# Key and value products of head pair i interleaved with the prompt attention of head pair i-1, and the samples' value projection in four column tiles

### Which function is being tuned?

```python
w_r = w_ukv.reshape(512, 16, 256); w_uk, w_uv = w_r[..., :128], w_r[..., 128:]
# prompt (256 tokens): keys and values of each head are built from the latent ckv
k_nope = einsum('bsc,chn->bshn', ckv, w_uk);  v = einsum('bsc,chv->bshv', ckv, w_uv)
s = (q_nope @ k_nope + q_pe @ kpe) * MLA_SCALE            # per block of 128 queries
o = softmax(where(causal, s, -inf)) @ v
# samples: queries go into the latent space, attend to 8 pages of 128 cached latents and the 4 new ones
q_lat = einsum('bthn,chn->bhtc', q_nope, w_uk)
acc = softmax(q_lat @ [pages, ckv_new] + q_rot @ [kpe pages, kpe_new]) @ [pages, ckv_new]
o = einsum('bhtc,chv->bthv', acc, w_uv)
mix = o.reshape(B, L, 2048) @ w_o
```

### What was edited?

- The key stage and the prompt stage become one stage written out in ten steps. In step i TensorE turns the key weights of pair i, makes the output products of pair i-2, the scores of pair i-1, keys, values and latent queries of pair i, and the transposes of the probabilities of pair i-1. ACT and DVE get the same order.
- Key weights are turned over with 8 transposes of the unsplit `W` in place of 16 products with `identr`.
- The staging copies `qs2`, `qp2`, `vs2` are gone; `kno` and `vt` have two buffers. The outputs go to `att` in f32, and are halved to `Ah` and `Al` in groups of four heads beside the value projection.
- The value projection takes `accT` (32 columns) as weights and 128 columns of `wov` as moving data, in four column tiles; its output then goes through four transposes.
- SP loads the pages of pair 0 between pieces of `w_ukv`, those of pair 1 when the last value products are done, two pieces of `w_o` after pair 3's pages.

```diff
@@ sync_program
+    sp.wait_ge(m.l_pg, 16)
+    for i in range(8):
+        if i >= 4:
+            sp.wait_ge(m.kv_t, i - 3)
+        load(S_UKV, i, 0, wk[:, :, 512 * i:512 * i + 512], lambda x: x.rearrange("p (k n) -> p k n", k=4))
+        if i == 3:
+            sp.wait_ge(m.slot_used, S_KPE + 2)
+            cache_pages(sp, m, a, 0, range(0, 4))
+        if i == 5:
+            cache_pages(sp, m, a, 0, range(4, 8))
...
-    cache_pages(sp, m, a)
+    sp.wait_ge(m.slot_used, S_WO)
+    cache_pages(sp, m, a, 1, range(NPG))
...
     sp.wait_ge(m.spv_mm, 3)
+    for k in range(4):
+        sp.dma_start(m.wov[:, k, :].rearrange("p (h n) -> p h n", h=HM), wk4[:, k, :, 1, :]).then_inc(m.l_ov, 16)
@@ tensor_program
+    def keys_w(i):
...
+        pe.wait_ge(m.w_full[j], split_value(S_UKV, i, 0))
+        if i:
+            pe.wait_ge(m.kv_tc, i)
+        for h in range(2):
+            for k in range(4):
+                last = tr(ps[:, h, 128 * k:128 * k + 128], w[:, k, h, 0, :], 128)
+        last.then_inc(m.kv_t, 1)
+
+    def keys_values(i):
...
+        pe.wait_ge(m.split_done, S_UKV + i + 1)
+        if i:
+            pe.wait_ge(m.kv_ev, i)
...
+        last.then_inc(m.kv_q, 1)
+
+    def p_scores(i):
+
+        pe.wait_ge(m.kv_ev, i + 1)
         for u in range(2):
-            qp, kp = m.qp2[64 * u:64 * u + 64, :], m.kpe[64 * u:64 * u + 64, :]
+            qp, kp = m.qp[64 * u:64 * u + 64, i, :], m.kpe[64 * u:64 * u + 64, :]
             for c0, at, n in ((0, 0, 128), (128, 128, 256)):
...
+    def p_probs(i):
+
         for u in range(2):
-            pe.wait_ge(m.pa_p, 2 * t + (u + 1))
+            pe.wait_ge(m.pa_p, 2 * i + u + 1)
...
+    def p_values(i):
+
+        if i:
+            pe.wait_ge(m.patt_out, i)
         for u in range(2):
...
+            pe.wait_ge(m.pa_tc, 2 * i + u + 1)
...
+    for i in range(HM // 2 + 2):
+        if i < HM // 2:
+            keys_w(i)
+        if i >= 2:
+            p_values(i - 2)
+        if 1 <= i <= HM // 2:
+            p_scores(i - 1)
+        if i < HM // 2:
+            keys_values(i)
...
+        if 1 <= i <= HM // 2:
+            p_probs(i - 1)
...
-            last = mm(ps[:, 4, NS * h:NS * h + NS], m.W[:, j, 128 * h:128 * h + 128], m.accT[:, i, h, :],
-                      i == 0 and h == 0, i == 3 and h == HM - 1)
...
+    pe.wait_ge(m.l_ov, 64)
+    for k in range(4):
+        for g in range(4):
+            for c in range(4):
+                h = 4 * g + c
+                last = mm(ps[32 * c:32 * c + 32, 4, 128 * g:128 * g + 128], m.accT[:, k, h, :],
+                          m.wov[:, k, 128 * h:128 * h + 128], k == 0 and g == 0, k == 3 and g == 3)
+    last.then_inc(m.ov_mm, 1)
+    pe.wait_ge(m.sv_done, 1)
+    for g in range(4):
+        last = tr(ps[:, 5, 128 * g:128 * g + 128], m.acc[:, 128 * g:128 * g + 128], 128)
+    last.then_inc(m.ov_tr, 1)
+    pe.wait_ge(m.attl_done, 5)
@@ scalar_program
+    for i in range(HM // 2 + 2):
+        if i < HM // 2:
+            act.wait_ge(m.kv_t, i + 1)
+            A(m.wukT[:], ps[:, 0:2, :], ACT.Copy).then_inc(m.kv_tc, 1)
+        if 1 <= i < HM // 2 - 1:
+            split(S_UKV, i + 1, 0)
+        if i >= 2:
+            act.wait_ge(m.pa_o, i - 1)
+            A(m.att[:, 2 * i - 4:2 * i - 2, 0:SEQ], ps[:, 7, :].rearrange("p (h n) -> p h n", h=2), ACT.Copy
+              ).then_inc(m.patt_out, 1)
+        if 1 <= i <= HM // 2:
+            for u in range(2):
+                act.wait_ge(m.pa_m, 2 * i - 1 + u)
...
+    for g in range(4):
+        A(m.Ah[:, 4 * g:4 * g + 4, 0:SEQ], m.att[:, 4 * g:4 * g + 4, 0:SEQ], ACT.Copy).then_inc(m.atth_done, 1)
+        if g == 1:
+            act.wait_ge(m.ov_mm, BASE["ov_mm"] + 1)
+            A(m.acc[:], ps[:, 4, :], ACT.Copy).then_inc(m.sv_done, 1)
+    act.wait_ge(m.ov_tr, BASE["ov_tr"] + 1)
+    A(m.Ah[:, :, SEQ:NT], ps[:, 5, :].rearrange("p (h t) -> p h t", h=HM), ACT.Copy).then_inc(m.atth_done, 1)
+    split(S_WO, 0, 0)
+    split(S_WO, 1, 0)
@@ vector_program
+    for i in range(HM // 2 + 1):
+        if 1 <= i < HM // 2 - 1:
+            split(S_UKV, i + 1, 0)
+        if i:
+            for u in range(2):
+                dve.wait_ge(m.pa_s, 2 * i - 1 + u)
+                own.after(TT(m.sc2[:, u, :], ps[:, 5 + u, 0:384], cm3, ADD))
...
+        if i < HM // 2:
+            dve.wait_ge(m.kv_k, i + 1)
+            V.tensor_copy(m.kno[:, i % 2], ps[:, 2, :].rearrange("p (h n) -> p h n", h=2))
+        if i:
+            for u in range(2):
+                dve.wait_ge(m.pa_e, 2 * i - 1 + u)
...
+        if i < HM // 2:
+            dve.wait_ge(m.slot_used, S_UKV + i + 1)
+            V.tensor_copy(m.vt[:, i % 2], ps[:, 3, :].rearrange("p (c n) -> p c n", c=2))
...
+            last.then_inc(m.kv_ev, 1)
```

More of the change, by code:

```diff
@@ L67 @@
 S_UKV = S_UQ + 8
-S_OV = S_UKV + 8
-S_WO = S_OV + 4
+S_WO = S_UKV + 8
 S_FFN1 = S_WO + 16
@@ L460, in k16 @@
             turn(t)
-        with sp.Fori(first, count) as t:
+        with sp.Fori(abs(first), count) as t:
             turn(t)
@@ L610, in sync_program, with out_w @@
     wk4 = a["w_ukv"][0].rearrange("(k p) (h g n) -> p k h g n", p=128, h=HM, g=2)
-    cache_pages(sp, m, a)
+    sp.wait_ge(m.slot_used, S_WO)
+    cache_pages(sp, m, a, 1, range(NPG))
+    wo = a["w_o_c"][0]
+    wov = wo.rearrange("(k p) n -> p k n", p=128)
+    def out_w(i):
+        if ring(S_WO, i) == 3:
+            sp.wait_ge(m.sa_tk, 8)
+        load(S_WO, i, 0, wov[:, 8 * (i % 2):8 * (i % 2) + 8, 256 * (i // 2):256 * (i // 2) + 256])
+    sp.wait_ge(m.spv_mm, 1)
+    cache_pages(sp, m, a, 2, range(NPG))
+    sp.wait_ge(m.spv_mm, 2)
+    cache_pages(sp, m, a, 3, range(NPG))
+    first = [i for i in range(4) if ring(S_WO, i) != 3]
+    for i in first[:2]:
+        out_w(i)
     sp.wait_ge(m.spv_mm, 3)
+    for k in range(4):
+        sp.dma_start(m.wov[:, k, :].rearrange("p (h n) -> p h n", h=HM), wk4[:, k, :, 1, :]).then_inc(m.l_ov, 16)
     for i in range(4):
-        load(S_OV, i, 0, wk4[:, i, :, 1, :], lambda x: x.rearrange("p (h n) -> p h n", h=HM))
-    k16(S_WO, a["w_o_c"][0], 0, 4)
+        if i not in first[:2]:
+            out_w(i)
+    k16(S_WO, wo, 0, 4, first=-1)
     mlp_and_inputs(1, S_FFN1, S_PLE1, S_GATE1)
@@ L623, in sync_program, with cache_pages @@
         sp.wait_ge(s, 16 * n)
-def cache_pages(sp, m, a):
+def cache_pages(sp, m, a, p, pages):
     ck, kp = a["cache_ckv"][0], a["cache_kpe"][0]
[L629 to L647, removed]
+    for n in pages:
+        full = m.cache_full[2 * (p % 2) + n // 4]
+        for x in range(2):
+            at = (2 * p + x) * NPG + n
+            page = sp.value_load(m.pgs[0:1, at:at + 1], min_val=0, max_val=ck.shape[0] - 1)
+            sp.dma_start(m.CK[2 * (p % 2) + x][:, n, :], ck[ds(page, 1), :, :].rearrange("g p n -> (g p) n")
+                         ).then_inc(full, 16)
+            sp.dma_start(m.KP[p % 2][:, n, ROPE * x:ROPE * x + ROPE],
+                         kp[ds(page, 1), :, :].rearrange("g p n -> (g p) n")).then_inc(full, 16)
 def tensor_program(pe, m):
     mm, tr = pe_matmul(m), pe_transpose(m)
-    pe.sem_inc(m.pa_o, 1)
     ps = m.ps
@@ L1000, in tensor_program @@
     pe.wait_ge(m.ckl_done, BASE["ckl_done"] + 1)
[L1001 to L1032, removed]
@@ new lines, in keys_values @@
+    def keys_values(i):
+        j = ring(S_UKV, i) % 2
+        wh = m.Wh[:, j, :].rearrange("p (k h g n) -> p k h g n", k=4, h=2, g=2)
+        wl = m.Wl[:, j, :].rearrange("p (k h g n) -> p k h g n", k=4, h=2, g=2)
+        pe.wait_ge(m.split_done, S_UKV + i + 1)
+        if i:
+            pe.wait_ge(m.kv_ev, i)
+        for h in range(2):
+            for k in range(4):
+                last = products(ps[:, 2, 256 * h:256 * h + 256], wh[:, k, h, 0, :], wl[:, k, h, 0, :],
+                                m.ckh[:, k, 0:SEQ], m.ckl[:, k, 0:SEQ], k == 0, k == 3)
+        last.then_inc(m.kv_k, 1)
+        for c in range(2):
+            o = ps[:, 3, 256 * c:256 * c + 256]
+            for k in range(4):
+                xh, xl = m.ckh[:, k, 128 * c:128 * c + 128], m.ckl[:, k, 128 * c:128 * c + 128]
+                mm(o, xh, wh[:, k, :, 1, :], k == 0, False)
+                mm(o, xh, wl[:, k, :, 1, :], False, False)
+                last = mm(o, xl, wh[:, k, :, 1, :], False, k == 3)
+        last.then_inc(m.slot_used, 1)
+        pe.wait_ge(m.kv_tc, i + 1)
+        for h in range(2):
+            for k in range(4):
+                last = mm(ps[:, 4, 128 * h + 32 * k:128 * h + 32 * k + 32], m.wukT[:, h, 128 * k:128 * k + 128],
+                          m.qn[:, 2 * i + h, SEQ:NT], True, True)
+        last.then_inc(m.kv_q, 1)
```

195 lines of the change are left out of this document (71 added, 124 removed).

### What did one profiled run look like?

How to read it: one execution, slowest core, us unless ns; L and a number is a source line. 1 busy time by engine, 2 the same in 40 slices (tenths; PEclk the granted TensorE clock), 3 DMA queues, 4 the chain that set the end, 5 groups by cost and what they waited for, 6 DMA issues and landing times.

```text
span 3482.4 us, 53627 instructions
## 1 busy us (share of the span) xinstructions
PE 3155.1 (91%) x21930; PEld 2972.3 (85%) x21930; DVE 1625.7 (47%) x1736; ACT 1116.8 (32%) x1072; POOL 134.5 (4%) x147
## 2 busy tenths in 40 slices
PE   4999739979999999999898696789999999999987
PEld 4999627759999999999898694448999999999987
DVE  4664345555544444444455632332544444444444
ACT  2333421113333333333343223322333333334333
POOL 2000000001000000000010000000100000000002
PEclk9999856769999999999999885797999999999998
DMA  4545300114455555555444311254455555555442
GB/s 129 157 136 164 103 13 26 40 49 148 147 167 165 162 167 165 161 168 165 137 157 122 109 32 54 55 158 133 153 164 169 161 165 168 160 165 168 160 137 81
DMA packets 454681, 456.23 MB, mean 131 GB/s; under 512 B 22218, under 2 KB 440075, under 8 KB 453982
## 3 DMA queue, kind: packets, MB, share of 16 engines
q1 hardware_dynamic: 454608, 455.23, 42.3%
HBM read 446.97 MB, written 8.22 MB: 131 GB/s over the span
## 4 chain that ended last, share of the span: by engine, by line
PE 84%; DVE 8%; ACT 4%; issue 3%; DMA 1%; SPq 0%; POOL 0%; ACTq 0%; DVEq 0%; POOLq 0%
PE ps L1193 82%; PE ps L1200 2%; ACT Wh L1223 2%; DVE Wl L1546 1%; DVE acc L1643 1%; DVE Al L1569 0%; DVE TT L1819 0%; DMA W<-in_w_in_a 0%; SPq L465 0%; ACT sc L1466 0%; DMA gw<-in_lru_wi 0%; DVE S L1842 0%; DVE hT L1573 0%; POOL ssacc L2105 0%; DVE ckT L2033 0%
## 5 line engine op out<-in xcount | busy, mean ns | idle before, releaser
L1546 DVE TENSOR_TENSOR Wl<-W,Wh 128x2048 fp32r<-128x2048 f32 (+2 forms) x408 | 910.2, 2233 | 1126.0 <-ACT Wh L1223 1100.5
L1223 ACT ACTIVATE Wh<-W 128x2048 fp32r<-128x2048 f32 (+2 forms) x408 | 758.0, 1860 | 1237.6 <-PE ps L1193 1218.1
L1193 PE MATMUL ps<-Ah,Wh 128*128 128x288 f32 x3344 | 994.8, 297 | 35.1 <-DVE Wl L1546 28.1
L1193 PE MATMUL ps<-Ah,Wl 128*128 128x288 f32 x3344 | 990.3, 296 | 0.0
L1193 PE MATMUL ps<-Al,Wh 128*128 128x288 f32 x3344 | 989.6, 296 | 0.0
L1193 PE MATMUL ps<-Bh,Wh 128*128 128x288 f32 x2704 | 802.0, 297 | 11.5 <-DVE Bl L1860 10.3
L1193 PE MATMUL ps<-Bh,Wl 128*128 128x288 f32 x2704 | 800.0, 296 | 0.0
L1193 PE MATMUL ps<-Bl,Wh 128*128 128x288 f32 x2704 | 799.7, 296 | 0.0
L1193 PEld LDWEIGHTS ps<-Ah,Wh 128*128 128x128 f32 x3344 | 630.7, 189 | 40.0 <-DVE Wl L1546 29.6
L1193 PEld LDWEIGHTS ps<-Al,Wh 128*128 128x128 f32 x3344 | 630.4, 189 | 0.5
L1193 PEld LDWEIGHTS ps<-Ah,Wl 128*128 128x128 f32 x3344 | 630.5, 189 | 0.3
(11 more groups left out here) (385 smaller groups left out, 2540.4 us busy)
## 6 DMA issues: line engine op xcount, KB each, us to landing
W<-in_w_up SPq DMA_DIRECT2D x128, 1024.0 KB, 5.5
W<-in_w_down SPq DMA_DIRECT2D x128, 1024.0 KB, 5.4
W<-in_w_in_a SPq DMA_DIRECT2D x48, 1024.0 KB, 5.4
W<-in_w_ple_gate SPq DMA_DIRECT2D x32, 1024.0 KB, 5.3
W<-in_w_out_a SPq DMA_DIRECT2D x16, 1024.0 KB, 5.4
CK<-in_cache_ckv SPq DMA_DIRECT2D x64, 256.0 KB, 2.6
W<-in_w_o_c SPq DMA_DIRECT2D x16, 1024.0 KB, 5.4
W<-in_w_ukv SPq DMA_DIRECT2D x12, 1024.0 KB, 6.1
```

What stands on the lines that cost most here:

```text
L1193: return m.nc.tensor.matmul(out, w, x, start=start, stop=stop)
L1223: last = A(x, w, ACT.Copy)
L1546: last = TT(low, w, f(high), SUB)
```

### How long did it take before?

| | us |
|---|---|
| median of 3 runs | 3490.63 (3486.29 to 3497.63) |
| the profiled execution | 3484.17 |
| its span | 3482.4 |
| key stage and prompt stage, 1997.27 to 2229.47 | 232.2 |
| paged stage, 2229.47 to 2361.25 | 131.8 |
| value projection to first product of `w_o`, 2361.25 to 2392.03 | 30.8 |

### Faster or slower?

The kernel now needs 3.6% less time.

The changed kernel took 3367.55 us (median of four runs, 3352.72 to 3367.92) against 3489.41 for the kernel before (3486.29 to 3497.63): a ratio of 0.9637, 95% interval 0.9606 to 0.9668. The forecast was 3371. The profiled execution took 3352.72, with a span of 3350.9.

What follows compares the result with a forecast made beforehand. TensorE's waits and its time at 1.2 GHz were taken to bound the kernel; 102.8 us from the joined stage plus 16.6 from the projection, off 3484.2, gave 3364.8, or 3371 as a median; range 3354 to 3402.

Steps and rivals of the forecast that it cites:

- 119.4: Total saving forecast: 102.8 us in the joined stage plus 16.6 in the value projection with its handover.
- A pair at 14.46 us: Joined stage: TensorE's work for one head pair at 2.4 GHz, 14.46 us, 115.7 for eight.
- The slow clock, 3.7 + 4.7: Joined stage: time lost at 1.2 GHz, 3.7 us in the first pair and 4.7 in the others.
- the 129.4: Joined stage's forecast time, 113.5 + 7.5 + 3.7 + 4.7 = 129.4 us, against 232.2 before.
- The cover, 0.2 us worked out: Joined stage: softmax and key copy end at 13.4 us, before TensorE asks for the probabilities at 13.56.
- First rival, the queues: Joined stage: in-order queues make TensorE wait out each softmax, 23 us more, total 3394; chance 0.13.
- The clock as a rival: Joined stage: clock stays at 1.2 GHz, stage 234.5 us, total 3480, no measurable change; chance 0.03.
- The projection, 6.5: Value projection: 128 records in four column tiles take 6.5 us, in place of 25.2.
- the lower bound of 5.3: Value projection: 0.041 us a record, from narrow records in two tiles, taken as the price of an issue, gives 5.3.
- The handover: After the value projection: copies and splits on ACT and DVE grow from 5.6 us to 7.7.
- The second rival: Value projection: column tiles run one after another, 13.7 or 27.4 us, total 3378 to 3392; chance 0.08.
- SP's queue, the paged stage, the table loads: Page and weight loads costed at nothing, paged stage unchanged at 132 us, only one table load on the chain.

Runs made afterwards that it cites:

- the second profile: The changed kernel run and profiled again with no edit: median 3366.23 us, joined stage 123.50 us; the profiled execution took 3364.81.
- The run with the wide products last: Against a kernel finishing each head pair before the next, narrow latent-query products moved ahead of the value products: median 3406.63 us, joined stage 164.94.
- one subtraction more: Changed kernel with each DVE split's subtraction made twice in steps 2 to 7: median 3361.70 us, joined stage 123.98.
- the run with two: Changed kernel with each DVE split's subtraction made three times in steps 2 to 7: median 3377.70 us, joined stage 139.66.
- the serial run: Changed kernel with each head pair finished (keys, scores, softmax, values) before the next begins: median 3425.71 us, joined stage 181.80.
- tiles in turn: Changed kernel with all value-projection records of one column tile before those of the next: median 3369.57 us, projection and handover 20.13.

### Why was the prediction right, point by point?

The mechanism was right: TensorE sets the pace, and the queues of ACT and DVE don't. That the median came out only 3.5 us under the forecast is partly luck. In the stages the change is worth 128.8 us, not 119.4, because two terms were too dear; the medians differ by 121.9 because most of the changed kernel's runs, to judge by the second profile, came late to the joined stage. The two misses of opposite sign nearly cancel.

- **A pair at 14.46 us.** Measured 14.48, as a sum of small misses: 14 transposes 1.56 (0.87 + 0.90 forecast), scores 4.07 (3.79).
- **The slow clock, 3.7 + 4.7: the term that was mis-sized.** The first pair lost 10.76 - 8.49 = 2.3, the others nothing (1.00 over 86.88 us). So 6.1 us of the 8.4 were not lost, and the stage came out 5.9 under the 129.4. The forecast had named the cause, narrow products and a wait on DVE behind them, and then kept half the loss although that wait goes. The run with the wide products last shows that cause, for a pair that waits.
- **The cover, 0.2 us worked out.** At least 2.3 (one subtraction more cost the steps nothing), some 3.9 by the run with two. Two chains were summed in full where the second overlaps the first.
- **First rival, the queues.** It wasn't so; its price of 23 us was too low as well, for it left the clock out: where TensorE waits out each softmax, in the serial run, the waits make 20.3 and the clock 38.0 more. With DVE late, a wait of 0.73 us cost 2.56 a step.
- **The clock as a rival.** It was wrong for this order, but nearer than 0.03 suggests: the same instructions in serial order stand at 0.72.
- **The projection, 6.5: mis-sized too.** It took 3.75, under the lower bound of 5.3. That bound took 0.041 us, a row of records in two tiles, for the price of an issue; four tiles go at 0.029. The handover was 7.2 (7.7).
- **The second rival** is what the kernel does with its tiles in turn: 12.96 (13.7 worked out).
- **SP's queue, the paged stage, the table loads** came out as forecast: TensorE waits for no page or weight in the six steps, 131.56 us, one load.

### What carries over to other kernels?

Price a wait of TensorE together with the clock behind it: in the serial order the clock cost nearly twice what the waits did, and a short wait was costly where narrow products stood before it, so put wide work between narrow products and a wait. When one order makes TensorE the bound, read the order of its records next: neighbours in different column tiles, and equal tile shapes kept together, gave 9 and 13 us in their stages with no instruction added or removed. Copies and splits that stand behind the last product of a stage, but don't need it, belong ahead of that wait.

### What did the runs show of the hardware that was not expected?

- Four column tiles ran 3.5 times as fast as the same records one tile after the other (3.75 and 12.96 us).
- Alternating tiles of 128 and of 64 rows were dear: the eight records with the keys took 1.99 us so and 1.41 in a group, with the same products. Whether the loads of the weights or the change of the tile's shape makes the difference stays open.
- Transposes of f32 ran at either level, by what stood before them: behind 16 narrow products 14 took 1.56 us without a wait, and 3.28 after a wait of 0.73.
